# Output projection two segments behind, with the gate products and squared decay on other engines

**Profile.** How to read it: one execution, slowest core, us unless ns; L and a number is a source line. 1 busy time by engine, 2 the same in 40 slices (tenths; PEclk the granted TensorE clock), 3 DMA queues, 4 the chain that set the end, 5 groups by cost and what they waited for, 6 DMA issues and landing times.

```text
span 791.5 us, 11495 instructions; the slowest of 8 cores (785.0 to 791.5 us)
## 1 busy us (share of the span) xinstructions
PE 726.0 (92%) x3690; PEld 361.5 (46%) x3690; DVE 507.3 (64%) x760; ACT 370.7 (47%) x617; POOL 301.6 (38%) x316
## 2 busy tenths in 40 slices
PE   1778796897889999999999999999999999999995
PEld 1335342443444455555555555555555444444442
DVE  2346959686878888878878888888877042222222
ACT  3369674866565555555555555555554021101111
POOL 6046437554556545345344334344346011000000
PEclk9999898999979999999999999999999999999998
DMA  9979259562997315550551341241235833332321
GB/s 197 144 213 196 73 143 223 102 159 67 180 208 195 111 49 80 80 81 2 79 81 15 41 54 19 36 54 22 32 54 88 195 132 134 107 107 106 107 81 53
DMA packets 77212, 81.14 MB, mean 103 GB/s; under 512 B 31712, under 2 KB 61792, under 8 KB 77152
## 3 DMA queue, kind: packets, MB, share of 16 engines
q1 hardware_dynamic: 41424, 55.99, 25.6%
q0 software_dynamic: 35728, 24.42, 22.9%
HBM read 78.66 MB, written 19.32 MB: 124 GB/s over the span
## 4 chain that ended last, share of the span: by engine, by line
PE 77%; DVE 6%; DMA 5%; issue 5%; ACT 3%; POOL 2%; DVEq 0%; POOLq 0%; ACTq 0%; SPq 0%
PE ps L884 33%; PE ps L940 22%; PE ps L878 10%; PE ps L862 7%; PE ps L813 4%; DMA sb_arena<-w_in 4%; DVE sb_arena L1249 3%; ACT sb_arena L961 3%; POOL sb_arena L625 1%; DVE sb_arena L1231 1%; DVE sb_arena L1197 1%; DMA sb_xa<-xp 1%; ACT L961 1%; DMA sb_vecs<-vecs 1%; POOL sb_H L595 1%
## 5 line engine op out<-in xcount | busy, mean ns | idle before, releaser
L1329 DVE SCALAR_TENSOR_TENSOR sb_arena<-ps,sb_vecs,sb_arena 128x832 f32<-128x832 f32 (+4 forms) x384 | 284.5, 772 | 63.8 <-ACT sb_arena L961 53.7
L884 PE MATMUL ps<-sb_H,sb_xa 128*128 128x418 bf16 (+1 forms) x1536 | 274.6, 339 | 0.3 <-issue 0.3
L961 ACT ACTIVATE sb_arena<-ps,sb_vecs 128x832 f32<-128x832 f32 (+6 forms) x184 | 162.4, 892 | 167.5 <-PE ps L884 136.3
L884 PEld LDWEIGHTS ps<-sb_H,sb_xa 128*128 128x128 bf16 x1536 | 150.2, 98 | 122.8 <-issue 0.7
L650 POOL TENSOR_TENSOR sb_arena<-sb_arena 128x832 bf16<-128x832 f32 (+1 forms) x72 | 125.1, 1738 | 192.0 <-ACT sb_arena L961 156.6
L961 ACT ACTIVATE sb_arena<-sb_arena 128x832 f32<-128x832 f32 (+5 forms) x126 | 102.8, 831 | 184.7 <-DVE sb_arena L1384 157.2
L813 PE MATMUL ps<-sb_H,sb_arena 128*128 128x448 bf16 (+4 forms) x480 | 100.1, 372 | 9.2 <-ACT sb_arena L961 6.0
L562 POOL TENSOR_SCALAR sb_stats<-sb_stats 128x1 f32<-128x1 f32 x51 | 15.8, 311 | 228.1 <-ACT sb_arena L961 226.7
L878 PE MATMUL ps<-sb_H,sb_xa 128*128 128x512 bf16 x384 | 86.6, 379 | 0.0
L1384 DVE TENSOR_TENSOR sb_arena<-ps,sb_arena 128x1024 f32<-128x1024 f32 x17 | 20.8, 1223 | 92.3 <-PE ps L940 92.3
L940 PE MATMUL ps<-sb_arena 128*128 128x512 bf16 x340 | 78.9, 379 | 0.0
(11 more groups left out here) (84 smaller groups left out, 527.2 us busy)
## 6 DMA issues: line engine op xcount, KB each, us to landing
sb_xa<-ffn_up POOLq DMA_DIRECT2D x24, 512.0 KB, 7.9
x1s<-sb_arena SPq DMA_DIRECT2D x17, 512.0 KB, 5.4
sb_arena<-x1s SPq DMA_DIRECT2D x17, 512.0 KB, 4.2
y<-sb_arena SPq DMA_DIRECT2D x17, 512.0 KB, 2.9
sb_xa<-xp SPq DMA_DIRECT2D x16, 512.0 KB, 7.5
sb_arena<-xp SPq DMA_DIRECT2D x16, 512.0 KB, 5.0
sb_arena<-ffn_down POOLq DMA_DIRECT2D x5, 512.0 KB, 11.1
sb_arena<-w_in POOLq DMA_DIRECT2D x2, 1024.0 KB, 26.5
```

Of the source, the lines that this page charges most:

```text
L884: ins = e.matmul(bk[:, SLOT_AT + n0 * i:SLOT_AT + n0 * i + UP_N[i]], lhsT=wt[:, kc, :], rhs=H[:, kc, c0 + n0 * i:c0 + n0 * i + UP_N[i]], s ...
L961: return e.activation(out=out, in_=in_, func=func, **kw)
L1329: e.scalar_tensor_tensor(out=o_, in0=i_, scalar=vcol(V_FCW, a * 48 + ch), in1=o_, op0=ALU.mult, op1=ALU.add).then_inc(s["v_ut"], 1)
```

**Old kernel.**

- median of 3 runs: 793.28 us (791.67 to 793.88)
- profiled execution: 793.03 us, span of its slowest core 791.5 us
- TensorE busy: 726.0 us (92%)
- VectorE busy: 507.3 us (64%)
- ScalarE busy: 370.7 us (47%)
- GpSimd busy: 301.6 us (38%)
- chain that ended last: TensorE 77%, VectorE 6%, DMA 5%, issue 5%, ScalarE 3%, GpSimd 2%

**Reference program.**

```python
def layer(x, ...):
    h = rmsnorm(x, norm1_g)
    z = h @ w_in                                  # zx, zg, zp: 512 columns each
    xc, new_lru_buf = causal_dwconv(zx, lru_buf, lru_conv_w, lru_conv_b)
    # rg_lru(xc):
    r = sigmoid(xc @ wa + ba); i = sigmoid(xc @ wx + bx)   # 8 heads of 64
    log_a = -8 * r * softplus(-lam)
    a = exp(log_a); mult = sqrt(1 - exp(2 * log_a))
    hl = scan(h = a * h + mult * i * xc)
    lru_out = hl * gelu(zg)
    pool_out = windowed_means(zp, (2, 4, 8, 16)) ...       # minus zp, times wg, times scale
    x = x + concat([lru_out, pool_out]) @ w_out
    h2 = rmsnorm(x, norm2_g)
    uc, new_ffn_buf = causal_dwconv(h2 @ ffn_up, ffn_buf, ffn_conv_w, ffn_conv_b)
    return x + (gelu(uc[..., :3072]) * uc[..., 3072:]) @ ffn_down
```

**Change tried.** TensorE does the output projection of segment k-2 in segment k: two of its tiles between zp and the pool products, the rest at the end, and that of segment 3 after the loop. The product of state and gate goes from GpSimd to VectorE, behind the scan. The squared decay is a second exponential on ScalarE, with doubled scale and bias, instead of a product on GpSimd. Tiles 4 to 7 are loaded as soon as the pool's columns of w_in have come, ahead of its gate columns; tiles 6 and 7 are normalised into the buffers `xn2`, and in segment 0 zg comes behind the gates. The bank numbers follow TensorE's order.

```diff
+    def o_of(k):
+        return O_OF[k - 2] if k >= 2 else ()
     def left_of(k):
-        return O_OF[k - 2][-2:] if k >= 2 else ()
+        return O_OF[k - 3][-1:] if k >= 3 else ()
+    def now_of(k):
+        return o_of(k) if k == NSEG - 1 else o_of(k)[:-1]
...
+        def xn1_of(j):
+            return xn2[j % 2] if j in (6, 7) else xn1[j % 2]
...
                 q.wait_ge(s["in_win1"], 16)
+                for j in N1_OF[1]:
+                    load_xa(j)
                 e.dma_start(out=stpool.rearrange("p a b c -> p (a b c)"), in_=stpool_d[:, :]).then_inc(s["in_stpool"], 16)
                 q.wait_ge(s["in_win2"], 16)
-                for j in N1_OF[1]:
-                    load_xa(j)
...
-                def mix(k, c):
...
-                    e.tensor_tensor(out=H[:, c, col:col + L], in0=a2[c][:, 0:L], in1=gz[c][:, 0:L], op=ALU.mult).then_inc(s["p_mix"], 1)
-                def squares(k):
...
-                        e.tensor_tensor(out=a2[c][:, 0:L], in0=tr[c][:, 0:L], in1=tr[c][:, 0:L], op=ALU.mult).then_inc(s["p_a2"], 1)
...
                     if k == 0:
                         for c in P_ORD:
                             w_in_mm(k, 4 + c)
-                        w_in_mm(k, 8)
-                        w_in_mm(k, 9)
                         n1_turn(n1[0])
-                        w_in_mm(k, 10)
                         n1_turn(n1[1])
-                        w_in_mm(k, 11)
                         gates_mm(k)
                         n1_turn(n1[2])
+                        w_in_mm(k, 8)
                         n1_turn(n1[3])
+                        for i in range(9, 12):
+                            w_in_mm(k, i)
...
                     for c in P_ORD:
                         w_in_mm(k, 4 + c)
+                    for j in o[:2]:
+                        w_out_mm(k - 2, j)
                     for c in P_ORD:
                         pool_mm(k, c)
                     gates_mm(k)
                     for i in range(8, 12):
                         w_in_mm(k, i)
-                    w_out_mm(k - 1, o[0])
-                    w_out_mm(k - 1, o[1])
-                    w_out_mm(k - 1, o[2])
-                    if len(o) == 4:
-                        w_out_mm(k - 1, o[3])
+                    for j in o[2:]:
+                        w_out_mm(k - 2, j)
+                for j in O_OF[NSEG - 2]:
+                    w_out_mm(NSEG - 2, j)
...
                 def decay(k):
...
+                        act(a2[c][:, 0:L], tr[c][:, 0:L], AF.Exp, scale=dcol(D_H2C, c), bias=dcol(D_H2C, c)).then_inc(s["a_exp"], 1)
                         act(tr[c][:, 0:L], tr[c][:, 0:L], AF.Exp, scale=dcol(D_HC, c), bias=dcol(D_HC, c)).then_inc(s["a_exp"], 1)
...
+                    for c in c2:
...
+                        e.tensor_tensor(out=H[:, c, col:col + L], in0=a2[c][:, 0:L], in1=gz[c][:, 0:L], op=ALU.mult).then_inc(s["v_mix"], 1)
...
                         recurrence(k - 1, (0, 1))
-                        for j in left[1:]:
+                        for j in left_of(k):
                             n2_xn(j)
-                        recurrence(k - 1, (2, 3))
+                        for j in o[:1]:
+                            x1_add(j)
+                        recurrence(k - 1, (2,))
+                        for j in o[1:2]:
+                            x1_add(j)
+                        recurrence(k - 1, (3,))
+                        for j in now[:2]:
+                            n2_xn(j)
                         f1(k)
...
```

More of the change, by code:

```diff
@@ L22 @@
 V_CW, V_CB, V_BA, V_BX, V_LAM, V_PS, V_FCW, V_FCB, NV = 0, 16, 20, 24, 28, 32, 36, 180, 228
-D_HBA, D_HBX, D_HC = 0, 4, 8
+D_HBA, D_HBX, D_HC, D_H2C = 0, 4, 8, 12
 P0 = 384
@@ L264, in build_program @@
         number_zp(k, P_ORD)
+        for j in o[:2]:
+            number_wout(j)
         number_pool(k)
@@ L267, in build_program @@
         number_zg(k, range(4))
-        number_wout(o[0])
-        number_wout(o[1])
-        number_wout(o[2])
-        if len(o) == 4:
-            number_wout(o[3])
-    left, o = left_of(NSEG), O_OF[NSEG - 1]
+        for j in o[2:]:
+            number_wout(j)
+    for j in O_OF[NSEG - 2]:
+        number_wout(j)
+    o = O_OF[NSEG - 1]
     number_up(0, 1)
@@ L297, in build_program @@
         stats = sb("stats", [128, 168])
-        der = sb("der", [128, 12])
+        der = sb("der", [128, 16])
         mhalf = sb("mhalf", [128, 1])
@@ L480, in _, with to_h @@
                     load_xb(j)
-                for k in range(NSEG + 1):
+                def to_h(j):
+                    turn_n2(j)
+                    if j + 3 < NTILES:
+                        load_xb(j + 3)
+                for k in range(NSEG):
                     n1 = N1_OF[k + 1] if 0 < k < NSEG - 1 else ()
                     ahead = N1_OF[k + 2] if k + 2 < NSEG else ()
-                    o = O_OF[k - 1] if k > 0 else ()
-                    left = left_of(k)[1:] if 2 <= k < NSEG else ()
+                    o = o_of(k)
+                    now = now_of(k)
                     for j in n1[:2]:
@@ L489, in _ @@
                         load_xa(j)
-                    for j in left:
-                        turn_n2(j)
-                        load_xb(j + 3)
+                    for j in left_of(k):
+                        to_h(j)
+                    for j in o[:2]:
+                        spill_x1(j)
+                    for j in now[:2]:
+                        to_h(j)
                     for j in n1[2:]:
@@ L502, in _ @@
                         e.dma_start(out=hc.rearrange("p a b c -> p (a b c)"), in_=stffn_d[:, :]).then_inc(s["in_stffn"], 16)
-                    for j in o:
+                    for j in o[2:]:
                         spill_x1(j)
[L505 to L509, removed]
+                        if j in now:
+                            to_h(j)
+                for j in O_OF[NSEG - 2] + O_OF[NSEG - 1]:
+                    spill_x1(j)
+                    to_h(j)
                 q.wait_ge(s["p_olc"], 4)
@@ L651, in gate_mult @@
                                     op=ALU.mult).then_inc(s["p_gm"], 1)
-                def squares(k):
[L654 to L660, removed]
-                        e.tensor_tensor(out=a2[c][:, 0:L], in0=tr[c][:, 0:L], in1=tr[c][:, 0:L], op=ALU.mult).then_inc(s["p_a2"], 1)
                 for k in range(NSEG):
                     n1 = N1_OF[k + 1] if k + 1 < NSEG else ()
-                    o = O_OF[k - 1] if k > 0 else ()
-                    left = left_of(k)
+                    o = o_of(k)
+                    now = now_of(k)
                     if k == NSEG - 1:
@@ L681, in _ @@
                         rstd1(n1[0])
+                        rstd1(n1[1])
                         half_sums(k, P_ORD[:1])
-                        rstd1(n1[1])
+                        rstd1(n1[2])
+                        half_sums(k, P_ORD[1:2])
+                        rstd1(n1[3])
+                        half_sums(k, P_ORD[2:3])
                         e.dma_start(out=w_out_bf, in_=w_out_v[:, :, :]).then_inc(s["in_wout"], 16)
-                        half_sums(k, P_ORD[1:3])
-                        rstd1(n1[2])
-                        rstd1(n1[3])
                         q.wait_ge(s["in_stpool"], 16)
@@ L695, in _ @@
                         half_sums(k, P_ORD[:3])
-                        for j in left[1:]:
+                        for j in left_of(k):
+                            rstd2(j)
+                        for j in now[:1]:
+                            rstd2(j)
+                        for j in now[1:2]:
                             rstd2(j)
@@ L699, in _ @@
                             rstd1(j)
[L700 to L703, removed]
+                    for j in now[2:]:
                         rstd2(j)
-                    if k == 2:
+                    if k == 3:
                         q.wait_ge(s["h2T%d" % ((S_TILE - 1) % 2)], 16 * ((S_TILE + 1) // 2))
@@ L712, in _ @@
                             rstd1(j)
-                for c in range(4):
-                    mix(NSEG - 1, c)
+                o = O_OF[NSEG - 2]
+                rstd2(o[0])
+                rstd2(o[1])
+                rstd2(o[2])
                 state_terms()
@@ L971, in n1_sq @@
                         q.wait_ge(s["h1T%d" % (j % 2)], h1_landed(j - 2)[j % 2])
-                    elif j >= 2:
+                    elif j >= N1_PE:
+                        q.wait_ge(s["pe_n1"], j - 3)
+                    elif 2 <= j < 6:
                         q.wait_ge(s["pe_n1"], j - 1)
-                    act(xn1[j % 2], xa[:, j % 4, :], AF.Square, scale=1.0 / 32.0, accum_out=stat(0, j, 0)).then_inc(s["a_n1sq"], 1)
+                    act(xn1_of(j), xa[:, j % 4, :], AF.Square, scale=1.0 / 32.0, accum_out=stat(0, j, 0)).then_inc(s["a_n1sq"], 1)
                 def n1_out(j):
@@ L984, in n2_sq @@
                         q.wait_ge(s["h2T%d" % (j % 2)], 16 * (j // 2))
+                    else:
```

(74 more changed lines are left out.)

34 lines of the change are left out of this document (14 added, 20 removed).

**Estimate beforehand.** It took TensorE's mixer waits as time to win, with VectorE's 35.9 of 40 us limiting each segment. Taking 12 us in the segments and 3 at the start gave 793.3 - 15 = 778 us, range 766 to 790.

**Outcome.** The edit cost 2.7% of the run time.

The changed kernel took 814.51 us (median of 4 runs, 813.81 to 814.90), the one before 792.56 us (with one more run beside the change): ratio 1.0272, 95% interval 1.0257 to 1.0287. The profiled execution took 814.9 us, its slowest core's span is 813.4 us.

The account below looks back on a forecast made before the run.

Parts of the forecast that it names:

- The 18.2 us of waits that came within reach: TensorE's mixer waits: 8.4 us for tree sums, 3.7 for the taps' bank, 6.1 for GpSimd's product before the output projection.
- counting 12 us of them as time gained: In the mixer's segments, 12 us saved, under a ceiling of some 16 us over the loop's four segments.
- the gates' wait for the banks that the additions free: Gates wait for banks that two residual additions free, behind the scans; ScalarE's 6.0 us emptying wait may stay or grow.
- Two ready output tiles fill the first two waits.: Between zp and pool products, two output tiles fill TensorE's waits for tree sums (8.4 us) and the taps' bank (3.7).
- VectorE's load as the limit, at most 4.1 us more a segment: Four products at 1.01 us raise VectorE from 31.8 to 35.9 of 40 us; a segment shrinks by about 4 at most.
- 3 us at the start: Before the transposes, earlier tiles 4 to 7 save an estimated 4 of 12.0 us of waits; 3 us taken.
- A higher clock: TensorE standing less should lift its granted clock, 0.83 and 0.91 in a segment; nothing counted for it.
- The way to slower: Additions and products in VectorE's list delay scans, tanh and gates: 3 us more in four segments, 802 us; slower chance 0.12.

**Why the prediction was wrong.**

**The main cause.** A loop through several engines paces a segment: taps, scans, tanh, zg, decay, root, normalisation and transposes of the next tiles, their products with w_in, next taps. What the change fills are waits of TensorE beside this loop, and what it moves lies in the loop. The largest part of the loss, 11.6 of the 22.0 us, is the place of the two output tiles between zp and the pool products. With the two tiles, their residual additions and ScalarE's squares of them put back behind zg, and nothing else undone, the kernel took 801.37 us beside 791.00 us of before; the changed one took 814.51 us beside 792.56 us (the 11.6 are good to a few us: one run of that kernel lay 7 us above its other three). Nearly as much, 10.5 us, goes when instead the product of state and gate and the squared decay return to GpSimd (802.50 us beside 791.00). The projection two behind instead of one costs 3.4 us (801.37 for 797.98 us, near the noise). These three add up to more than the loss, since each was measured with the others in the kernel; with the projection one behind and all its tiles behind zg, the moved operations and the new start cost 7.0 us (797.98 against 791.00 us).

The traces show how the place costs. A segment 2 that starts at nearly the same time (107.13 and 107.55 us) has its first tanh at 129.54 us with the tiles behind zg and at 139.51 us with them in the middle, and segments 2 and 3 last 43.1 and 40.4 us there, 47.6 and 44.8 us here. (In the kernel before they lasted 45.0 and 44.9 us, with as many output tiles in the two together: so the filled waits did not shorten them.) With the tiles in the middle the residual additions stand among the scans in VectorE's list, the gates wait for banks that these additions free (9.7 us of TensorE), and ScalarE waits for the additions with the tanh behind (35.9 us from 100 to 250 us, 8.3 us in the kernel before).

**The 18.2 us of waits that came within reach: 14.4 of them went.** The pool's tree sums fell from 8.4 to 3.8 us, the taps' bank from 3.7 and GpSimd's product from 6.1 to nothing. The step that failed is counting 12 us of them as time gained. They were slack of TensorE beside a loop that other engines pace, and TensorE stood elsewhere instead: in front of the middle tiles (10.3 us), the gates (9.7 us) and the products of segment 2 (9.3 us). With seven eighths of the middle tiles' matmuls left out, about 18 us of TensorE, the slowest of cores 4 to 7 took 812.0 us for 812.7. The prediction did name the gates' wait for the banks that the additions free, and put no price on it.

**"Two ready output tiles fill the first two waits."** They were ready but had no bank: the eight PSUM banks are taken in turn, so the tiles take the banks of zx, and these come free by the same taps for which the pool products had waited. Giving them zp's banks, by putting zp ahead of zx, took that wait away and the time rose to 817.4 us on these cores (812.7): the gates' wait for the additions was 26.8 us. So the bank was not what cost, and the gap had only moved.

**VectorE's load as the limit, at most 4.1 us more a segment.** The prediction took VectorE's busy time as what a segment cannot go below. The product took 0.63 us, not 1.01, and VectorE's busy time fell, 507.3 to 505.2 us, since f1 (its product of a gate with the convolution's result) went from 1.01 to 0.62 us and the scans from 1.46 to 1.19. The limit was never reached: the sum of busy time did not show the delay, which came from waits between the lists.

**The cost that the sum left out: the second exponential.** The prediction priced VectorE's products and put ScalarE's decay at nothing without a reason. It takes 5.3 us a segment instead of 2.7 and lies in the loop, between zg and the root. With the squared decay alone back on GpSimd the slowest of cores 4 to 7 took 805.3 us for 812.7, 7.4 us less; with the products back too, 800.4 us, another 4.9.

**3 us at the start.** Loading tiles 4 to 7 earlier was to take 4 us off TensorE's waits before the transposes. Apart from the first load these grew, from 12.0 to 15.2 us, and segment 1 began at 68.38 us, not 68.91: 0.5 us.

**A higher clock.** The prediction expected it and counted nothing. TensorE's busy time rose, 726.0 to 730.0 us, with the core's mean granted clock 0.962 where it had been 0.973. TensorE stood longer at a stretch: behind the 9.3 us wait ahead of segment 2 the granted clock was 0.50, the lower of its two levels (1.2 GHz), from 107.5 to 113.5 us, and the 64 products there took 15.3 us where those of segment 3 took 12.4.

**The way to slower** was named rightly (additions and products in VectorE's list delay the scans, so the tanh, gates, zg and transposes slip) and priced wrongly: 3 us in each of four segments made 802 us, with a chance of 0.12. The end of the last tanh of segment 2 alone comes 7.8 us later than with the tiles behind zg (143.8 for 136.0 us). What it also lacked is the lag: with the projection two behind, segment 1 has none, where four tiles had run before; it ends 7 us earlier (107.55 for 114.55 us) though 13.8 us of work left it, since TensorE then waits 9.3 us for transposes. That work comes back behind segment 4, which with it takes 20.6 us more than before (58.1 for 37.5 us), and the up products start at 258.10 us for 241.95.

What stays open is how the 11.6 us of the place divide. The tiles' TensorE time, the banks that the taps free and ScalarE's list order were each taken away alone, and gave 0.7, -4.7 and some 3 us. The additions among the scans and the gates' banks that they free stayed in all three; that these two are what costs is likely, but no run changed them alone.

**What to carry to other kernels.**

Before filling an engine's waits, follow the loop from one segment to the next through all engines, and ask how much of that engine's work is in its length; a run that leaves out some of that work shows it. Price every operation that moves, on the engine that gets it. Filler work brings followers (here an addition and a square a tile, in two other lists), and these need a place behind the loop's own operations, not among them. In a ring of banks, ask of each tile put in which release its bank waits for, and who will wait for its own release.

**What the runs showed of the hardware.**

VectorE's f1, two operands in SBUF, took 1.014 us at 448 columns in the kernel before, where GpSimd's products of state and gate ran beside it, and 0.622 us once these were gone. With the squared decay alone back on GpSimd it stayed at 0.618 us, with the products back too it took 0.938 us, so it was the products. The scans fell from 1.46 to 1.19 us; one beside such a product took 2.06 us, the one ahead of it 1.14. Segments 2 and 3 before:

```profile
140.11 5.70 POOL L595 TENSOR_TENSOR sb_H<-sb_arena 128x448 bf16<-128x448 f32 x4
141.84 5.00 DVE L1223 SCALAR_TENSOR_TENSOR sb_arena<-sb_arena 128x448 f32<-128x448 f32 x4 [0.74 <-ACT sb_arena L961]
178.15 1.13 POOL L595 TENSOR_TENSOR sb_H<-sb_arena 128x448 bf16<-128x448 f32 x1 [1.96 <-DVE sb_arena L1249]
178.15 2.06 DVE L1249 TENSOR_TENSOR_SCAN sb_arena<-sb_arena 128x448 f32<-128x448 f32 x1
```

The taps, which read one operand from PSUM, took 0.675 and 0.676 us; in segment 2 before they ran from 123.15 to 130.34 us, from 124.82 us on beside GpSimd's tree sums. The Trainium skill's page "SBUF — State Buffer", section "Who interferes with whom", has a rule for this: a VectorE instruction with two SBUF inputs contends with a GpSimd instruction that reads SBUF, one with at most one SBUF input, outside the two-port modes, does not. The trace agrees on both sides.

GpSimd's product took 1.434 us on average at 448 columns where VectorE takes 0.632 us. In the run with the projection one behind the loop was 4 us ahead of before at the up products; that the shorter products, f1 and scans did this was not tried apart. The gain was then lost at the end, in a wait of 6.8 us for the up taps.

The order within a list shows in ScalarE's timeline: the squares of the middle tiles ahead of the tanh held the first of these, which did not need them. The Trainium skill's page "PSUM — Partial Sum Buffer", section "Engine vs sequencer instructions", says that the queues of ScalarE, VectorE and GpSimd are strict FIFO. The timeline of segment 2 agrees: the pool's outputs begin at 134.22 us, behind the square that waited 7.62 us, though the first of the pool products was done at about 132.0 us.
